# Hyena projection weights, constants and the first diagonal made in the filter stage of a hybrid layer; modulation and square sums respread

## The chip, the cores and the metric

The program runs on the 8 cores of one Trainium2 chip, the same program on each with its own part of the tokens. A time is the device time in microseconds (us) of the slowest core. Each core has five engines: TensorE (PE, with its weight loads PEld), VectorE (DVE), ScalarE (ACT), GpSimd (POOL) and SyncE (SP, which issues DMAs here). ACT issues DMAs too, on a queue of its own. "kc x2" and the like in rows are counts.

## The reference, cut to what matters

One layer of a diffusion backbone: 2048 tokens of 1024 channels, a normalized and modulated input `h`, a neighbourhood attention and a Hyena branch side by side, then a gated ConvFFN. The change lies in the Hyena branch.

```python
sh_mix, sc_mix, ... = adaln(c, w_mod, b_mod, 6)
h = rmsnorm(x, norm_mix_pre) * (1 + sc_mix) + sh_mix
hy = h @ w_in[hyena columns] + b_in
x0, x1, v = split(dwconv(hy, conv_w, conv_b), 3)      # 3 taps along the tokens
k = hyena_filter(...)                                 # small MLP with sines, times exp(-t*|decay|)
k = k / sum(|k|)
y_hy = x0 * (fft_conv(x1 * v, k) + (x1 * v) * skip)
```

## The kernel before, in words

The program is a row of stages, each a block of five instruction streams (one for each engine) that ends with a barrier; within a block all order comes from semaphores that the code sets by hand. Three stages matter here.

**Filter stage** (`filter_phase`, L150 to L543). Two small layers with sines (PE L320, DVE L493 to L499, ACT L407 to L413), then 32 tiles of the filter, two for each of 16 steps `t` (L355 to L371 on PE). Tile `n` is one matmul on PE (L333), an exponential on ACT (`decays`, L430), a product on DVE into `kc` (L516), its magnitude on ACT (L436) and a sum over tiles on POOL into `ksum` (L293). From step 2 on DVE picks, for its core, between the two tiles of a step (`ksel`, L521 and L527), and ACT stores `ksel` to HBM (L446, 256 KB). `ksel` has two buffers, so the pick of step `t` waits until the store of step `t-2` has landed (`kc_stored`, L520).

Other work is threaded through the 32 tiles:
- four groups of the modulation row (`modulation`, PE L309, ACT L398) stand before the tiles, two of them after the second layer; a flip of the row into columns follows tile 6 (L363, DVE L506);
- squares of the first 512 tokens, 8 chunks, on ACT (`square`, L386 and L390) at the tiles 10, 12, ... 24, added up on POOL (L298) one tile later. The squares have two buffers `sq`, so `square(k)` waits for `x_used`, the sum of chunk `k-2`;
- squares of the core's own window, 8 chunks `xl` (ACT L394, PE L351), from tile 12 on, with two load buffers.

SP's own order is: weights of the layers, `w_mod` in 8 pieces of 1 MB, the first 512 tokens (`load_tokens(0)`, 2 MB), the eight `xl` chunks (each waits for a free buffer), the second 512 tokens (`load_tokens(1)`, 2 MB), and at the end the first two weight chunks of the next stage, 512 KB each, into the tile `u` that the stage no longer reads (L276, after 26 and 28 magnitudes). SP waits for all of these before the stage can end.

**Hyena input stage** (`hyena_input_phase`, L543 to L844). It multiplies `h`, in 4 groups of 512 tokens, by 8 weight chunks of 128 columns. Each product takes three matmuls, because weights and activations are split into a high and a low part (L134 to L136). The weights are split by ACT (`split_hi`, L1187) and POOL (`split_lo`, L1192), the activations by ACT (`high`, L674) and DVE (`scale` L734, `low` L739). For group 0 the first two chunks are multiplied together, k by k, as the low parts come (`OUTER`, L647 to L654); the other 30 products follow one after the other. Six of the eight weight chunks are loaded at this stage's start (L595). In each of groups 0 to 2 the squares of the next group are taken (ACT L688, POOL L615) and summed by PE (L628) after chunk 4. ACT and DVE apply the 3 taps and multiply; `own_tokens` (L753) gathers this core's own 258 tokens, three steps for each of the 4 channel chunks in the last group.

**Hyena stage** (`hyena_phase`). It begins with loads; DVE waits there for `x_own` before its first long work (L1078).

## Time and profile before

| what | us |
|---|---|
| median of 3 runs | 1097.05 |
| lowest, highest | 1095.08, 1103.11 |
| the profiled execution | 1101.96 |
| its span, on the slowest core (7) | 1100.2 |
| spans of the 8 cores | 1077.4 to 1100.2 |

The profile is of one execution; all its times count from the span's start on core 7. The profiled execution has 1.8 us around its span. A row gives start, duration, engine, line, operation, output and inputs, and in brackets how long the engine was idle before it and what ended that.

### The profile page before, as it was taken

To read this page: it belongs to the slowest core of one execution; us is meant where nothing else is said; L and a number is where in the kernel's file an instruction comes from. 1 tells how busy PE (TensorE), PEld (TensorE's weight loads), DVE (VectorE), ACT (ScalarE), POOL (GpSimd) and SP (SyncE) were. 2 spreads that over 40 slices of the span, in tenths; PEclk is the share of its full clock that TensorE was granted. 3 is DMA by queue.
4 is the path that set the end of the run, shared out by engine and by line. 5 is a ranking of instruction groups with operands and counts; after the bars stand their busy time and mean duration, and the time that the engine had idled before them with its cause. 6 is when DMAs were issued, how large, how long until landed. Compare 5 with 4: busy or idle time off the path is not lost. (4 is left out here: it accounts for less than half of the span.)

```text
span 1100.2 us, 13233 instructions; the slowest of 8 cores (1077.4 to 1100.2 us)
## 1 busy us (share of the span) xinstructions
PE 916.9 (83%) x5014; PEld 732.0 (67%) x5014; DVE 733.0 (67%) x1004; ACT 412.9 (38%) x677; POOL 470.6 (43%) x243
## 2 busy tenths in 40 slices
PE   5876578999995899987697996699678499997995
PEld 1122256888883666665597995378578389997995
DVE  5675676868763599996686777567572558987003
ACT  0366653433311332210432104135433366665332
POOL 0056745203000067783123203423365459887682
PEclk9996678999997999998799997589898799999898
DMA  6934570300003433120947774012453146665461
GB/s 169 283 133 132 186 202 1 77 1 1 1 1 102 144 115 115 57 77 20 289 129 205 204 224 123 21 55 76 122 166 96 58 129 181 187 176 171 136 188 42
DMA packets 54664, 131.87 MB, mean 120 GB/s; under 512 B 6269, under 2 KB 12037, under 8 KB 54535
## 3 DMA queue, kind: packets, MB, share of 16 engines
q1 hardware_dynamic: 48551, 118.15, 36.7%
q10 hardware_dynamic: 6050, 12.87, 3.9%
q8 instruction: 40, 0.66, 0.3%
q14 instruction: 23, 0.19, 0.1%
HBM read 122.48 MB, written 5.77 MB: 117 GB/s over the span
## 5 line engine op out<-in xcount | busy, mean ns | idle before, releaser
L1192 POOL TENSOR_TENSOR ring_w_lo<-ring_w_raw,ring_w_hi 128x1024 fp32r<-128x1024 f32 x80 | 194.2, 2437 | 83.3 <-ACT ring_w_hi L1187 83.0
L1187 ACT ACTIVATE ring_w_hi<-ring_w_raw 128x1024 fp32r<-128x1024 f32 x80 | 84.4, 1057 | 83.9 <-DMA ring_w_raw<-in_w_up 38.5
L134 PE MATMUL up_acc<-ffn_hi,ring_w_hi 128*128 128x258 f32 x352 | 100.9, 287 | 8.1 <-DVE ffn_lo L2172 5.6
L134 PE MATMUL hyin_acc<-hyin_act_hi,hyin_w_hi 128*128 128x512 f32 x256 | 103.4, 404 | 4.1 <-DVE hyin_act_lo L739 2.8
L135 PE MATMUL hyin_acc<-hyin_act_lo,hyin_w_hi 128*128 128x512 f32 x256 | 101.3, 396 | 0.0
L136 PE MATMUL hyin_acc<-hyin_act_hi,hyin_w_lo 128*128 128x512 f32 x256 | 101.3, 396 | 0.0
L136 PE MATMUL up_acc<-ffn_hi,ring_w_lo 128*128 128x258 f32 x352 | 100.6, 286 | 0.0
L135 PE MATMUL up_acc<-ffn_lo,ring_w_hi 128*128 128x258 f32 x352 | 100.1, 284 | 0.0
L975 PE MATMUL hy_own<-hy_x_own,hy_w_own 128*128 128x260 f32 x320 | 75.1, 390 | 3.0 <-ACT hy_x_own L1053 2.9
L293 POOL TENSOR_TENSOR filt_ksum<-filt_ksum,filt_kabs 128x512 f32<-128x512 f32 x32 | 43.9, 1371 | 78.4 <-ACT filt_kabs L436 77.1
L975 PEld LDWEIGHTS hy_own<-hy_x_own,hy_w_own 128*128 128x128 f32 x320 | 61.7, 194 | 21.0 <-issue 7.7
L134 PEld LDWEIGHTS up_acc<-ffn_hi,ring_w_hi 128*128 128x128 f32 x352 | 67.5, 192 | 9.2 <-issue 6.3
L135 PEld LDWEIGHTS up_acc<-ffn_lo,ring_w_hi 128*128 128x128 f32 x352 | 67.6, 192 | 0.0
L136 PEld LDWEIGHTS up_acc<-ffn_hi,ring_w_lo 128*128 128x128 f32 x352 | 67.5, 192 | 0.0
L134 PEld LDWEIGHTS hyin_acc<-hyin_act_hi,hyin_w_hi 128*128 128x128 f32 x256 | 49.2, 192 | 17.8 <-DVE hyin_act_lo L739 4.1
L1192 POOL TENSOR_TENSOR loc_w_lo<-loc_w_raw,loc_w_hi 128x1024 fp32r<-128x1024 f32 x12 | 29.5, 2460 | 66.7 <-ACT loc_w_hi L1187 66.7
L615 POOL TENSOR_TENSOR hyin_xsum<-hyin_xsum,hyin_sq 128x512 f32<-128x512 f32 x21 | 27.9, 1326 | 68.1 <-ACT hyin_sq L688 65.8
L134 PE MATMUL down_acc<-hid_hi,ring_w_hi 128*128 128x256 f32 x176 | 51.1, 291 | 6.2 <-PEq L122 6.2
L135 PEld LDWEIGHTS hyin_acc<-hyin_act_lo,hyin_w_hi 128*128 128x128 f32 x256 | 49.1, 192 | 10.7 <-issue 0.7
L136 PEld LDWEIGHTS hyin_acc<-hyin_act_hi,hyin_w_lo 128*128 128x128 f32 x256 | 49.0, 192 | 10.6
L1495 DVE SCALAR_TENSOR_TENSOR loc_wm_and_sum<-loc_wm_and_sum,cond 128x512 f32<-128x512 f32 x56 | 46.3, 827 | 14.5 <-DMA loc_wm_and_sum<-in_w_mod 9.8
L1100 DVE TENSOR_TENSOR hy_prod<-hy_spec_u,hy_spec_k 128x1024 f32<-128x1024 f32 x28 | 53.4, 1962 | 0.8
(394 smaller groups left out, 2572.1 us busy)
## 6 DMA issues: line engine op xcount, KB each, us to landing
ring_w_raw<-in_w_up SPq DMA_DIRECT2D x44, 512.0 KB, 3.6
loc_wm_and_sum<-in_w_mod SPq DMA_DIRECT2D x64, 256.0 KB, 4.4
ring_w_raw<-in_w_down SPq DMA_DIRECT2D x22, 512.0 KB, 3.7
hy_w_own<-in_w_in SPq DMA_DIRECT2D x20, 512.0 KB, 3.9
filt_wm<-in_w_mod SPq DMA_DIRECT2D x8, 1024.0 KB, 15.6
ring_w_raw<-in_w_merge SPq DMA_DIRECT2D x14, 512.0 KB, 3.8
hy_kc<-scratch_kc SPq DMA_DIRECT2D x9, 512.0 KB, 4.7
att_bias<-in_rpb SPq DMA_DIRECT2D x16, 288.0 KB, 2.9
```

The lines of the kernel that those rows point to most:

```text
L134: nc.tensor.matmul(out, w_hi, x_hi, start=first, stop=False)
L135: nc.tensor.matmul(out, w_hi, x_lo, start=False, stop=False)
L136: return nc.tensor.matmul(out, w_lo, x_hi, start=False, stop=last)
L293: nc.gpsimd.tensor_tensor(ksum[:, :], ksum[:, :], kabs[:, n % KABS, :], ALU.add).then_inc(ksum_done, 1)
L615: nc.gpsimd.tensor_tensor(xsum[:, :], xsum[:, :], sq[:, k % 2, :], ALU.add).then_inc(x_used, 1)
L975: last = nc.tensor.matmul(own[:, j % QB, 0:NQ], w_own[:, j % WQ, k, :], x_own[:, k, :], start=(k == 0), stop=(k == KD - 1))
L1100: tt(prod[:, i % 2, n, :], flat(us[:, a, :]), flat(ks[:, b, :]), ALU.mult).then_inc(prods, 1)
L1187: self.nc.scalar.activation(self.hi[:, slot, :, :], self.raw[:, slot, :, :] if there is None else there, ACT.Copy).then_inc(self.hi_done, 1)
L1192: self.nc.gpsimd.tensor_tensor(self.lo[:, slot, :, :], self.raw[:, slot, :, :] if there is None else there, self.hi[:, slot, :, :].bitcast ...
L1495: nc.vector.scalar_tensor_tensor(out, wm[:, n % WM, :], core.cond[:, kk, 0:1], out, ALU.mult, ALU.add).then_inc(mod_step, 1)
```

## The change

Weights: SP loads all eight hyena weight chunks in the filter stage, into the four rows of `u`, once the sine layers no longer use it; the next stage loads none. Sums: the squares get four buffers (`SQ`), the window chunks three (`XL`), and the window's squares start two tiles later on ACT and four later on PE. Modulation: groups 2 and 3 are multiplied after tiles 6 and 10, the flip after tile 14. Constants: the four tap constants, the modulation columns, the reciprocal root of the first group and its diagonal matrix are made in the filter stage. In the input stage ACT splits one weight chunk after each `high` of group 0, squares go two by two behind chunks 0 to 3, the reciprocal of the window's roots moves from the first group to the stage's end, and the last group's own-token steps (12 of them) move to the start of the hyena stage.

Numbers and places:

```diff
-FIRST = 2
+FIRST = 8
...
     def first_weights(self, c):
-        return self.u[:, 0, ds(KD * P * c, KD * P)].rearrange("p (k c) -> p k c", c=P)
+        return self.u[:, c // 2, ds(KD * P * (c % 2), KD * P)].rearrange("p (k c) -> p k c", c=P)
...
-    WM, XL, KABS, LAG = 4, 2, 4, 3
+    WM, XL, KABS, LAG, SQ = 4, 3, 4, 3, 4
...
-        MEAN_AT, FLIP_AT, LOCAL_AT = 28, 6, 12
+        MOD_AT = {6: 2, 10: 3}
+        MEAN_AT, FLIP_AT, LOCAL_AT = 28, 14, 14
```

SP, filter stage:

```diff
             load_tokens(1)
+            sp.wait_ge(layer, 4)
+            for c in range(2):
+                sp.wait_ge(moved[c], 16)
             for c in range(FIRST):
-                sp.wait_ge(kabs_done, 2 * N_T - 6 + 2 * c)
                 sp.dma_start(core.first_weights(c), d["w_in"][U0 + c]).then_inc(next_x, 16)
```

PE, filter stage:

```diff
-            for g in range(2, GROUPS):
-                modulation(g)
...
                 tile(n)
+                if n in MOD_AT:
+                    modulation(MOD_AT[n])
...
-                if n % 2 == 0 and 0 <= (n - LOCAL_AT) // 2 < KD:
-                    local_squares((n - LOCAL_AT) // 2)
+                if n % 2 == 0 and 0 <= (n - LOCAL_AT - 2) // 2 < KD:
+                    local_squares((n - LOCAL_AT - 2) // 2)
```

ACT, filter stage:

```diff
-                if k >= 3:
-                    act.wait_ge(x_used, k - 1)
-                nc.scalar.activation(sq[:, k % 2, :], core.x_group[:, 0, k, :], ACT.Square).then_inc(x_sq, 1)
+                if k > SQ:
+                    act.wait_ge(x_used, k - SQ + 1)
+                nc.scalar.activation(sq[:, k % SQ, :], core.x_group[:, 0, k, :], ACT.Square).then_inc(x_sq, 1)
...
-            modulation(2)
             act.wait_ge(ready, 3)
...
-                if n == 1:
-                    modulation(GROUPS - 1)
+                if n - 2 in MOD_AT:
+                    modulation(MOD_AT[n - 2])
```

DVE, filter stage, behind the last tile:

```diff
             nc.vector.reciprocal(rs[:, :], rs[:, :]).then_inc(rs_done, 1)
+            dve.wait_ge(rs_done, 1)
+            for m in range(PER):
+                nc.vector.tensor_scalar(diag[:, ds(P * m, P)], core.ident[:, :], rs[:, m:m + 1], None, ALU.mult).then_inc(diag_done, 1)
```

The input stage, its squares and SP:

```diff
-    SQ_AT, MEAN_AT, SPREAD_AT = (0, 1), 4, 5
+    SQ_AT, MEAN_AT, SPREAD_AT = (0, 1, 2, 3), 4, 5
...
-            for c in range(FIRST, CHUNKS):
-                ring.load(sp, c, d["w_in"][U0 + c])
```

The input stage, ACT:

```diff
             for k in range(KD):
                 high(0, k)
-                if k == 0:
-                    ring.split_hi(act, 1, core.first_weights(1))
-            for c in range(FIRST, CHUNKS):
-                ring.split_hi(act, c)
-            act.wait_ge(consts, 5)
+                if k + 1 < FIRST:
+                    ring.split_hi(act, k + 1, core.first_weights(k + 1))
...
                 act.wait_ge(mm_done, j + 1)
+                if g == 0 and not second:
+                    act.wait_ge(ring.ready, c + 2)
```

The input stage, DVE (own tokens, and the stage's end):

```diff
-                for j in range(2 * g - 1 if g else 0, 2 * g + 1 if g < GROUPS - 1 else BLOCKS):
+                for j in range(2 * g - 1 if g else 0, 2 * g + 1):
...
-            nc.vector.reciprocal(core.rs[:, :], core.rs[:, :]).then_inc(own_rs_done, 1)
...
-            dve.wait_ge(own_step, BLOCKS * KH)
+            nc.vector.reciprocal(core.rs[:, :], core.rs[:, :]).then_inc(own_rs_done, 1)
             dve.wait_ge(own_rs_done, 1)
```

The hyena stage, DVE, ahead of its wait for `x_own`:

```diff
+            for n, j in enumerate(range(BLOCKS - 3, BLOCKS)):
+                for q in range(KH):
+                    if n:
+                        dve.wait_ge(own_step, KH * (n - 1) + q + 1)
+                    nc.vector.scalar_tensor_tensor(u_own[:, q, :], u[:, q, ds(BLK * j, LOCAL)], core.corec[:, OWN_BLK + j:OWN_BLK + j + 1], u_own[:, q, :],
+                                                   ALU.mult, ALU.add).then_inc(own_step, 1)
```

On PE, between the second layer and the window's first squares, the order before is this (`filt_ps_s` holds the modulation row, `filt_ps_h` the layers and then the tiles):

```order
L309 MATMUL filt_ps_s<-filt_wm,cond 2x512 x8
L320 MATMUL filt_ps_h<-u,filt_w 128x512 x2
L309 MATMUL filt_ps_s<-filt_wm,cond 2x512 x16
L333 MATMUL filt_ps_h<-filt_w,filt_sines 128x512 x7
L363 MATMUL filt_ps_m<-ident,filt_mod_row 128x2 x16
L333 MATMUL filt_ps_h<-filt_w,filt_sines 128x512 x6
L351 MATMUL filt_ps_n<-filt_xl,mean 32x416 x2
```

And in the changed kernel:

```order
L313 MATMUL filt_ps_s<-filt_wm,cond 2x512 x8
L324 MATMUL filt_ps_h<-u,filt_w 128x512 x2
L337 MATMUL filt_ps_h<-filt_w,filt_sines 128x512 x7
L313 MATMUL filt_ps_s<-filt_wm,cond 2x512 x8
L337 MATMUL filt_ps_h<-filt_w,filt_sines 128x512 x4
L313 MATMUL filt_ps_s<-filt_wm,cond 2x512 x8
L337 MATMUL filt_ps_h<-filt_w,filt_sines 128x512 x4
L366 MATMUL filt_ps_m<-ident,filt_mod_row 128x2 x16
L337 MATMUL filt_ps_h<-filt_w,filt_sines 128x512 x2
L352 MATMUL filt_ps_n<-filt_xl,mean 32x416 x2
```

The 16 modulation matmuls that stood ahead of tile 0 now stand behind tiles 6 and 10.

On SP, from the last window chunk of the filter stage to the token loads of the input stage, before (`u` is where the weights go, `x_group` the tokens):

```order
L247 DMA filt_xl<-in_xw 128x832
L248 DMA filt_xl<-in_ctx 128x256
L253 DMA x_group<-in_x 128x4x512 x2
L276 DMA u<-in_w_in 128x1024 x2
L540 UNCONDITIONAL_BRANCH
L595 UNCONDITIONAL_BRANCH
L1180 DMA hyin_w_raw<-in_w_in 128x1024 x6
L602 DMA x_group<-in_x 128x512 x16
```

And in the changed kernel:

```order
L249 DMA filt_xl<-in_xw 128x832
L250 DMA filt_xl<-in_ctx 128x256
L255 DMA x_group<-in_x 128x4x512 x2
L280 DMA u<-in_w_in 128x1024 x8
L567 UNCONDITIONAL_BRANCH
L622 UNCONDITIONAL_BRANCH
L627 DMA x_group<-in_x 128x512 x16
```

Six weight loads moved from behind the stage's barrier (the two branches) to ahead of it, still behind the last window chunk and the second tokens.

On ACT, at the start of the input stage, before (`hyin_w_hi` is a split of weights, `hyin_act_hi` a high part of activations, `hyin_carry` the first step behind a product):

```order
L1187 ACTIVATE hyin_w_hi<-u 128x1024
L674 ACTIVATE hyin_act_hi<-x_group,hyin_col 128x512
L1187 ACTIVATE hyin_w_hi<-u 128x1024
L674 ACTIVATE hyin_act_hi<-x_group,hyin_col 128x512 x7
L1187 ACTIVATE hyin_w_hi<-hyin_w_raw 128x1024 x6
L704 ACTIVATE hyin_carry<-hyin_acc 128x2
```

And in the changed kernel, the last of eight such pairs:

```order
L697 ACTIVATE hyin_act_hi<-x_group,norm_col 128x512
L1196 ACTIVATE hyin_w_hi<-u 128x1024
L697 ACTIVATE hyin_act_hi<-x_group,norm_col 128x512
L1196 ACTIVATE hyin_w_hi<-u 128x1024
L697 ACTIVATE hyin_act_hi<-x_group,norm_col 128x512
L726 ACTIVATE hyin_carry<-hyin_acc 128x2
```

The six later splits stood behind all high parts; now each stands between two of them.

## Rows read from the trace of the kernel before

**Rows 1.** Waits, first 150 us: who waited for whom: us in total, times, longest.

```profile
ACT filt_sq L390 <- POOL filt_xsum L298: 13.5, 5, 3.0
```

**Rows 2.** DVE's timeline, the 32 tiles (tiles 4, 16, 23, picks, end).

```profile
65.56 1.29 DVE L516 TENSOR_TENSOR filt_kc<-filt_ps_h,filt_dec 128x512 f32<-128x512 f32 x2 [1.58 <-DMA scratch_kc<-filt_kc]
...
88.70 0.68 DVE L516 TENSOR_TENSOR filt_kc<-filt_ps_h,filt_dec 128x512 f32<-128x512 f32 x1
...
111.49 0.69 DVE L516 TENSOR_TENSOR filt_kc<-filt_ps_h,filt_dec 128x512 f32<-128x512 f32 x1 [3.27 <-ACT filt_dec L430]
118.81 1.37 DVE L521 TENSOR_SCALAR filt_ksel<-filt_kc,corec 128x512 f32<-128x512 f32 x1 [6.63 <-DMA scratch_kc<-filt_ksel]
...
122.20 1.44 DVE L521 TENSOR_SCALAR filt_ksel<-filt_kc,corec 128x512 f32<-128x512 f32 x1
...
126.55 1.40 DVE L521 TENSOR_SCALAR filt_ksel<-filt_kc,corec 128x512 f32<-128x512 f32 x1
...
136.93 0.15 DVE L529 TENSOR_SCALAR rs_first<-filt_ps_m 128x4 f32<-128x4 f32 x1
```

**Rows 3.** ACT's timeline, end of the second layer, and one waiting square.

```profile
48.90 1.06 ACT L411 ACTIVATE filt_sines<-u 64x1024 f32<-64x1024 f32 x1
...
103.35 0.63 ACT L390 ACTIVATE filt_sq<-x_group 128x512 f32<-128x512 f32 x1 [2.60 <-POOL filt_xsum L298]
```

**Rows 4.** SP's timeline: second tokens, and the input stage's weights.

```profile
108.83 0.93 SPq L253 DMA_DIRECT2D x_group<-in_x  x2
...
141.35 3.08 SPq L1180 DMA_DIRECT2D hyin_w_raw<-in_w_in  x6
```

**Rows 5.** DMA issues in stretches 109.9:111, 120:121.5, 40:42, 108:110: KB each, us to landing.

```profile
scratch_kc<-filt_ksel ACTq DMA_DIRECT2D x1, 256.0 KB, 8.7
...
scratch_kc<-filt_ksel ACTq DMA_DIRECT2D x1, 256.0 KB, 2.0
...
filt_sines<-u ACTq DMA_DIRECT2D x1, 256.0 KB, 10.9
...
x_group<-in_x SPq DMA_DIRECT2D x2, 1024.0 KB, 10.0
```

**Rows 6.** Busy us by stretch, then granted clock, DMA share, GB/s.

```profile
110.00:120.00 10.00, 6.22 (x15) 1.43 (x16) 1.88 (x2) 7.38 (x11) 5.01 (x4) 0.67 0.97 293
...
141.00:150.00 9.00, 4.12 (x6) 1.76 (x7) 6.28 (x13) 3.98 (x5) 4.91 (x3) 0.50 0.83 229
```

**Rows 7.** Timelines of PE, POOL and DVE in the input stage, group 0.

```profile
146.98 0.80 PE L134 MATMUL hyin_acc<-hyin_act_hi,hyin_w_hi 128*128 128x512 f32 x1 [2.52 <-DVE hyin_act_lo L739]
...
182.10 1.87 PE L628 MATMUL hyin_ms<-mean,hyin_xsum 128*128 128x1 f32 x8 [3.87 <-POOL hyin_xsum L615]
...
147.16 2.36 POOL L1192 TENSOR_TENSOR hyin_w_lo<-u,hyin_w_hi 128x1024 fp32r<-128x1024 f32 x1 [2.32 <-ACT hyin_w_hi L1187]
157.80 14.20 POOL L1192 TENSOR_TENSOR hyin_w_lo<-hyin_w_raw,hyin_w_hi 128x1024 fp32r<-128x1024 f32 x6 [8.28 <-ACT hyin_w_hi L1187]
...
147.74 2.33 DVE L739 SCALAR_TENSOR_TENSOR hyin_act_lo<-x_group,hyin_col,hyin_act_hi 128x512 fp32r<-128x512 f32 x1 [0.15 <-ACT hyin_act_hi L674]
...
150.65 0.74 DVE L739 SCALAR_TENSOR_TENSOR hyin_act_lo<-x_group,hyin_col,hyin_act_hi 128x512 fp32r<-128x512 f32 x1
```

**Rows 8.** ACT's timeline: first steps behind products, one after the stall, two later.

```profile
191.41 0.17 ACT L704 ACTIVATE hyin_carry<-hyin_acc 128x2 f32<-128x2 f32 x1 [4.08 <-PE hyin_acc L136]
...
220.08 0.17 ACT L704 ACTIVATE hyin_carry<-hyin_acc 128x2 f32<-128x2 f32 x1 [0.55 <-PE hyin_acc L136]
...
225.52 0.17 ACT L704 ACTIVATE hyin_carry<-hyin_acc 128x2 f32<-128x2 f32 x1 [4.59 <-PE hyin_acc L136]
```

**Rows 9.** DVE: end of the input stage, start of the hyena stage, the reciprocal.

```profile
342.55 1.53 DVE L753 SCALAR_TENSOR_TENSOR u_own<-u,corec,u_own 128x258 f32<-128x258 f32 x3
...
363.54 3.25 DVE L1078 SCALAR_TENSOR_TENSOR hy_x_own<-hy_x_own,hy_col,hy_own 128x260 f32<-128x260 f32 x8 [17.88 <-DMA hy_x_own<-in_xw]
...
L782 DVE RECIPROCAL rs<-rs 128x512 f32<-128x512 f32 x1 | 3.3, 3341 | 0.0
```

More of the change, by code:

```diff
@@ L154, in filter_phase @@
 def filter_phase(nc, core):
-    d = core.d
+    d, vec, col = core.d, core.vec, core.norm_col
     half, quarter = SEQ, SEQ // 2
@@ L194, in filter_phase @@
         ksum = sb("ksum", [P, D_HYENA])
-        sq, xsum = sb("sq", [P, 2, BANK]), sb("xsum", [P, BANK])
+        sq, xsum = sb("sq", [P, SQ, BANK]), sb("xsum", [P, BANK])
         xl = sb("xl", [P, XL, WIN + CTX])
-        rs = core.rs_first
+        rs, diag = sb("rs", [P, PER]), core.diag_first
         ps_h = ps("ps_h", [P, half])
@@ L462, in _ @@
                     local_square((n + 1 - LOCAL_AT) // 2)
+            act.wait_ge(eps_added, 1)
+            nc.scalar.activation(rs[:, :], rs[:, :], ACT.Sqrt).then_inc(rooted, 1)
             for t in range((2 * N_T + LAG - 6) // 2 + 1, N_T):
@@ L465, in _ @@
             act.wait_ge(eps_added, 2)
-            nc.scalar.activation(rs[:, :], rs[:, :], ACT.Sqrt).then_inc(rooted, 1)
             nc.scalar.activation(core.rs[:, :], core.rs[:, :], ACT.Sqrt).then_inc(rooted, 1)
@@ L480, in chain @@
                 dve.wait_ge(wrap, done[0])
+            tt = nc.vector.tensor_tensor
+            const, b_in = core.const, vec[:, VEC["b_in"] + U0:VEC["b_in"] + U0 + 2 * KH]
+            per_chunk = lambda name: vec[:, VEC[name]:VEC[name] + 2 * KH]
             dve.memset(w3[FILTER_HIDDEN:, :], 0.0).then_inc(zeroed, 1)
+            tt(const[:, 0, :], per_chunk("hy_w0"), per_chunk("hy_w1"), ALU.add).then_inc(consts, 1)
+            tt(const[:, 1, :], per_chunk("hy_w0"), b_in, ALU.mult)
+            tt(const[:, 2, :], per_chunk("hy_w2"), b_in, ALU.mult)
+            dve.wait_ge(consts, 1)
+            tt(const[:, 0, :], const[:, 0, :], per_chunk("hy_w2"), ALU.add).then_inc(consts, 1)
+            dve.wait_ge(consts, 2)
+            tt(const[:, 0, :], const[:, 0, :], b_in, ALU.mult).then_inc(consts, 1)
+            dve.wait_ge(consts, 3)
+            tt(const[:, 0, :], const[:, 0, :], per_chunk("hy_b"), ALU.add).then_inc(consts, 1)
+            dve.wait_ge(consts, 4)
+            tt(const[:, 3, :], const[:, 0, :], const[:, 2, :], ALU.subtract)
             dve.memset(sines[FILTER_HIDDEN:, :, :], 1.0).then_inc(ready, 1)
@@ L709, in _ @@
                 if c in SQ_AT:
-                    for k in range(KD // 2 * SQ_AT.index(c), KD // 2 * SQ_AT.index(c) + KD // 2):
+                    for k in range(2 * SQ_AT.index(c), 2 * SQ_AT.index(c) + 2):
                         square(g + 1, k)
@@ L720, in _ @@
         def _(dve):
-            mod, tt = core.mod, nc.vector.tensor_tensor
-            per_chunk = lambda name: vec[:, VEC[name]:VEC[name] + CHUNKS]
+            tt = nc.vector.tensor_tensor
             taps = lambda name, c: vec[:, VEC[name] + c:VEC[name] + c + 1]
-            b_in = vec[:, VEC["b_in"] + U0:VEC["b_in"] + U0 + CHUNKS]
             def diagonal(g, src):
@@ L755, in own_tokens @@
                     last_of[q] = made[0]
-            diagonal(0, core.rs_first)
-            nc.vector.tensor_scalar(col[:, 2, :], mod[:, SC_MIX:SC_MIX + KD, 0], 1.0, None, ALU.add).then_inc(cols, 1)
-            nc.vector.tensor_copy(col[:, 1, :], mod[:, SH_MIX:SH_MIX + KD, 0]).then_inc(cols, 1)
-            dve.wait_ge(cols, 2)
-            tt(col[:, 0, :], col[:, 2, :], vec[:, VEC["mix_pre"]:VEC["mix_pre"] + KD], ALU.mult).then_inc(cols, 1)
-            dve.wait_ge(cols, 3)
             dve.wait_ge(spread, 1)
```

51 lines of the change are left out of this document (25 added, 26 removed).

## The prediction

> **What bounds the kernel now.** The last chain belongs to the down projection, far behind the change, so what counts is how much sooner the hyena stage can start. Between two barriers every stage starts when the slowest engine of the stage before is through; I therefore read the waits of the first 150 us, then the timelines of the engines that they name, then the DMA views.
>
> In the filter stage the one wait that repeats is ACT's, for a square buffer: 13.5 us in 5 times [rows 1]. Its place in ACT's order makes it costly. `square(k+2)` stands right behind the magnitude that POOL needs before it can add chunk `k`, so ACT stands still for POOL's two sums, 2.60 us [rows 3], and the exponentials behind it come late, for which DVE waits in turn (3.27 us at tile 23) [rows 2]. The tiles 16 to 23 start at 88.70 and 111.49, 22.8 us for 3.5 steps of two tiles, 6.5 us a step. Where no square waits, a step takes 126.55 - 122.20 = 4.35 us [rows 2].
>
> Right after, DVE waits 6.63 us for a store of `ksel` [rows 2]. That store took 8.7 us to land, where the same store takes 2.0 us on a quiet queue, and it was in flight beside the two 1 MB token loads that SP issued at 108.83 [rows 4, 5]. In that stretch the DMA engines were 97% busy, at 293 GB/s [rows 6]. So loads and stores already collide in this stage, and the change puts more loads exactly there.
>
> In the input stage PE begins at 146.98, 5.6 us behind the barrier (141.35, where SP issues its first weights). From there on it is almost always busy. Its only long stop is 3.87 us at 182.10, for the square sums of POOL [rows 4, 7], because POOL first had six weight splits to do (157.80 to 172.00) [rows 7].
>
> **The change part by part.** All steps go against the profiled execution, 1101.96 us (span 1100.2 us). It stands 4.9 us above the median 1097.05; I take the difference that I work out off the median.
>
> *Start of the tiles.* The second layer ends at 48.90 + 1.06 = 49.96 [rows 3]. With the 16 modulation matmuls gone from ahead of the tiles, these can start some 8 us sooner than before. But tile 4 waits for the first stores (65.56, released by a DMA) [rows 2], and those, issued at about 54.5 (an estimate: some five exponentials behind 49.96), now fall into the first loads. A transfer of the same size on ACT's queue took 10.9 us in that stretch, and 8.7 us in the later one [rows 5]: landing at 63.2 to 65.4. I take a gain of 2 us (bounds: 0, and 65.56 - 54.5 - 2.0 = 9 us if the stores land as on a quiet queue). The two modulation groups then lie in the wait for these stores and under DVE's work of the tiles 7 to 10, of which PE can be four ahead; I cost them at nothing, and if PE's clock has fallen by then, they cost about 3 us of that gain.
>
> *Squares with four buffers.* The wait goes: 3.5 steps x (6.5 - 4.35) = 7.6 us. What is late next is POOL and DVE together, in the same 4.35 us. The modulation columns add four tiny DVE operations, 0.6 us. The constants at the stage's start lie before DVE has a first layer to work on: nothing.
>
> *Loads.* With no collision the barrier would come at 141.35 - 2 - 7.6 - 6.6 + 0.6 = 125.7. But SP's order puts the weights behind the last window chunk and the second tokens, whose issue hangs on the tile loop. Before, they went out at 108.83, about tile 22 [rows 4]. Tile 22 is now due at 88.70 - 2 + 0.6 + 3 x 4.35 = 100.4, so the loads start near 101.5. From then on 0.56 MB of window, 2.10 MB of tokens, 8 x 0.524 = 4.19 MB of weights and five stores of 0.26 MB have to pass: 8.16 MB. At 293 GB/s [rows 6] that is 27.8 us; with 2.0 us for the last landing [rows 5] the loads end at 131.3. SP waits for them, so the barrier comes at about 132.5: 8.9 us sooner than before, 6.8 us later than the tiles alone would allow. With stores of 8.7 us, two in flight, a step takes about (8.7 + 0.3 + 2.9) / 2 = 6 us under the loads; four such steps end the tiles near 126, and the 4.4 us behind them (136.93 to 141.35 before) [rows 2, 4] end just under the loads. Bounds: the loads one fifth faster, 127.9; and the stores held until the loads are through, about 142 (a rival below).
>
> The Trainium skill puts the limit of HBM for one core at about 358 GB/s (DMA: Bandwidth & Descriptors, Specifications). By that figure, an estimate, the loads would take 22.8 us and the barrier come 5 us earlier; the trace's 97% busy stretch shows 293, so I stay with that.
>
> *Input stage, group 0.* The diagonal is ready, so the first sum goes out about 0.8 us sooner. But POOL's eight splits now follow one another from the start, since ACT feeds them one after each high part; before, it did the last six after DVE's low parts. A low part has two inputs in SBUF. The one that met a split, at 147.74, took 2.33 us and ended just behind the split (147.16 + 2.36); alone it takes 0.74 [rows 7]. So from then on they meet at each turn: DVE waits out a split, 14.20 / 6 = 2.37 us [rows 7]. Whether POOL then waits for the low part too, no row shows: a turn takes 2.37 us if it doesn't, 2.37 + about 0.7 if it does. I take 3.0, since the low part has to read the same memory between two splits. Counted from the barrier: first low part by 4.6, second behind split 1 by 8.0, six more turns to 26.1, and six matmuls at the lower clock of this stretch, 0.50 granted [rows 6]. A matmul takes 5.44 / 24 = 0.23 us in a later product (225.52 - 220.08 = 5.44 us) [rows 8], so twice that, 2.7 us: 28.8. Before, products 0 and 1 ended three products of 5.44 us ahead of PE's stop at 178.2 [rows 7, 8], at 161.9 or 20.5 us behind the barrier. That is a loss of 8.3 us. It buys that POOL has done its splits 26 us behind the barrier, not 30.6, and that the squares come two by two: the stop of 3.87 goes, half of its sums (1.87 us at the lower clock), and what the product behind it lost, which ended at 191.41 after 7.4 us instead of 5.44 [rows 7, 8]: 3.87 + 0.9 + 2.0 = 6.8 us back. Net +1.5 us (bounds: -0.8 - 6.8 = -7.6 if splits and low parts don't meet, -2.5 if POOL is never held, +4 if PE's clock stays down behind the loop).
>
> *End of the input stage.* The last own-token steps go, 1.53 us; a reciprocal of 512 columns comes behind the last product, 3.34 us [rows 9]. PE is done by then, so nothing covers it: +1.8 us (bounds: 0 and 3.3). The 12 own-token steps, 12 x 0.51 = 6.1 us, go into DVE's wait of 17.88 us for `x_own` [rows 9]: nothing; without that cover they would cost those 6.1 us.
>
> Sum: -8.9 + 1.5 + 1.8 = -5.6 us: 1096.4 for the profiled execution, 1091.4 for the median, 0.5% faster.
>
> **The rivals.**
>
> *Transfers and splits get along.* Stores land soon beside the loads, the loads move a fifth faster (barrier at 127.9), and DVE's low parts slip in between the splits: -13.4 - 7.6 + 1.8 = -19 us, 1078; with one of the two only, 1082 to 1087. For it: the 293 GB/s is a mean over 10 us that hold the start of the loads too. Against it: the rows of 8.7 and 2.33 us. 
>
> *Stores wait out the loads (slower).* The store of 8.7 us landed about when the 2 MB of tokens did (10.0 us) [rows 5]. If stores land only when all loads are through, the pick of step 13 waits until 131.3; three steps without POOL's help against them (6.5 us) and 4.4 us behind make the barrier 142.2: +0.8 + 1.5 + 1.8 = +4 us, 1101. It decides from stores of some 20 us on; with PE at the lower clock beyond the loop it reaches 1105.
>
> *The step stays at 6.5 us.* Something else than the square buffers holds the tiles, such as POOL's sums with DVE between them: the loads start 7.6 us later, -1.3 + 1.5 + 1.8 = +2 us, 1099. For it: the 4.35 us come from steps without squares on ACT, so no row shows a step with squares and without the wait.
>
> **How the numbers follow.** The forecast gets 0.55 (its own range 1086 to 1096), the first rival 0.26, the slower one 0.12, the unchanged step 0.07. About 1% is what a measurement tells from no change: below 1086.1 and above 1108.0. The first rival lies mostly below, and so does the low end of the forecast: 0.32 faster. Above lie parts of the slower rival with a clock that stays down, and of the unchanged step: 0.07. The rest, 0.61, is within 1%. The range goes from 1079 to 1101.
>
> **What would show it.** Right: no idle of ACT ahead of the squares; stores under the loads of 8 to 10 us; the eight weights landing last before the barrier at about 132; low parts of some 2.3 us in group 0; no stop of PE ahead of its first square sums; 3.3 us of reciprocal between the last product and the next stage. Wrong: a barrier before 128 or after 138, or low parts of 0.74 us beside splits.

## The result, and the profile after

The changed kernel took 1091.29 us in the median of 18 runs (1081.71 to 1140.72), the kernel before 1097.37 beside it on the same chip. The ratio is 0.9905, interval 0.9878 to 0.9933: some 10.4 us less, between 7.4 and 13.4. Both medians hold executions in which the cores of one die ran at a lower clock, and the ratios leave these out, so the two numbers differ; for the same reason the lengths of the input stage below are those of cores 4 to 7, the die on which the clock fell less. The time is inside the predicted range and the gain just inside the 1% that counts as no change, but it is nearly twice the 5.6 us of the forecast.

The profiled execution took 1093.0 us, its span 1091.2 us on core 1. Marks of the profiled executions, medians over the cores (lowest to highest in brackets):

| mark, us | before | after |
|---|---|---|
| first tile product on DVE | 58.3 (56.5 to 60.8) | 52.0 (50.8 to 52.6) |
| filter stage's end (POOL's first instruction behind the barrier) | 139.6 (138.1 to 142.9) | 131.3 (129.7 to 132.0) |
| first sums taken by ACT, behind that end | 23.6 | 24.1 |
| hyena stage's start, behind that end | 203.7 | 202.9 |
| hyena stage's start | 343.1 | 334.2 |
| tile 4 on DVE | 63.7 | 61.6 |
| tile 16 on DVE | 85.6 | 89.2 |

So 8.3 of the 8.9 us are won before the filter stage ends. Four profiles of kernels whose filter stage is that of the changed one ended it at 131.3, 130.7, 130.6 and 130.0; less than that spread isn't told from nothing below.

The waits of the first 131 us on core 1 (us in total, times, longest) have no row of ACT for a square buffer any more, where [rows 1] had 13.5 us. These are left:

```profile
ACT filt_kabs L438 <- DVE filt_kc L541: 13.8, 8, 3.4
...
DVE filt_kc L541 <- PE filt_ps_h L337: 10.8, 6, 4.4
...
DVE filt_ksel L546 <- DMA scratch_kc<-filt_ksel: 5.5, 3, 2.9
```

DVE's timeline on core 1, from tile 4 to the stage's end; it answers to [rows 2]:

```profile
61.95 1.31 DVE L541 TENSOR_TENSOR filt_kc<-filt_ps_h,filt_dec 128x512 f32<-128x512 f32 x2 [4.46 <-DMA scratch_kc<-filt_kc]
...
78.36 0.69 DVE L541 TENSOR_TENSOR filt_kc<-filt_ps_h,filt_dec 128x512 f32<-128x512 f32 x1 [3.22 <-PE filt_ps_h L337]
...
87.56 0.18 DVE L523 TENSOR_TENSOR mod<-filt_ps_m,vec 128x32 f32<-128x32 f32 x1
87.77 1.02 DVE L527 TENSOR_SCALAR norm_col<-mod 128x8 f32<-128x8 f32 x1
88.71 0.16 DVE L528 COPY norm_col<-mod 128x8 f32<-128x8 f32 x1
88.83 1.19 DVE L530 TENSOR_TENSOR norm_col<-norm_col,vec 128x8 f32<-128x8 f32 x1
89.94 1.27 DVE L541 TENSOR_TENSOR filt_kc<-filt_ps_h,filt_dec 128x512 f32<-128x512 f32 x2
...
102.38 1.27 DVE L541 TENSOR_TENSOR filt_kc<-filt_ps_h,filt_dec 128x512 f32<-128x512 f32 x2
...
106.88 1.27 DVE L541 TENSOR_TENSOR filt_kc<-filt_ps_h,filt_dec 128x512 f32<-128x512 f32 x2
111.06 1.18 DVE L546 TENSOR_SCALAR filt_ksel<-filt_kc,corec 128x512 f32<-128x512 f32 x1 [2.90 <-DMA scratch_kc<-filt_ksel]
...
121.58 0.49 DVE L546 TENSOR_SCALAR filt_ksel<-filt_kc,corec 128x512 f32<-128x512 f32 x1 [1.92 <-DMA scratch_kc<-filt_ksel]
...
130.36 0.18 DVE L562 RECIPROCAL rnorm<-filt_ps_n 128x4 f32<-128x4 f32 x1 [0.90 <-PE filt_ps_n L379]
```

Tile 4 waits for the first stores and starts 2.1 us earlier in the median of the cores (63.7 before, 61.6 after): 4.6 earlier on core 0, not at all on core 4 (61.45 before, 61.58 after). By tile 16 the lead has turned into a lag of 3.6 us (85.6 before, 89.2 after): tile 11 waits 3.22 us for PE, which has modulation group 3 in front of it, and the columns take 2.2 us. Then come steps of 4.5 us (102.38 to 106.88) with the squares in them, and at the end three waits for stores (2.90, 1.92 and 0.72 us). The last thing to end on DVE is `rnorm`, 130.36. From tile 16 to the stage's end it is 54.0 us before and 41.9 after: all that the stage wins, it wins there.

SP's timeline and, below it, the DMA issues from 104 to 126 us (KB each, median us to landing) answer to [rows 4] and [rows 5]; the window from 110 to 120 us to [rows 6].

```profile
101.51 0.93 SPq L255 DMA_DIRECT2D x_group<-in_x  x2
102.55 7.21 SPq L280 DMA_DIRECT2D u<-in_w_in  x8
```

```profile
u<-in_w_in SPq DMA_DIRECT2D x6, 512.0 KB, 17.9
scratch_kc<-filt_ksel ACTq DMA_DIRECT2D x4, 256.0 KB, 7.3
```

```profile
110.00:120.00 10.00, 4.82 (x12) 2.88 (x12) 7.44 (x8) 4.64 (x8) 9.20 (x7) 0.69 1.01 332
```

The loads start where the forecast put them (101.5). In these 10 us they move at 332 GB/s instead of 293, but over all their time, 101.5 to 130, the DMA queues moved 8.42 MB at 296 GB/s; stores beside them land in 7.3 us.

The input stage on core 1, DVE, then POOL (its first row is the stage's start), PE, and DVE at the stage's end, against [rows 7] and [rows 9]:

```profile
135.54 0.75 DVE L758 SCALAR_TENSOR_TENSOR hyin_act_lo<-x_group,norm_col,hyin_act_hi 128x512 fp32r<-128x512 f32 x1
...
137.11 2.35 DVE L758 SCALAR_TENSOR_TENSOR hyin_act_lo<-x_group,norm_col,hyin_act_hi 128x512 fp32r<-128x512 f32 x1 [0.15 <-ACT hyin_act_hi L697]
...
140.04 1.83 DVE L758 SCALAR_TENSOR_TENSOR hyin_act_lo<-x_group,norm_col,hyin_act_hi 128x512 fp32r<-128x512 f32 x1
...
131.64 0.20 POOL L631 MEMSET hyin_all_ones<- 128x128 f32 x1 [4.78 <-POOLq L122]
136.54 17.63 POOL L1201 TENSOR_TENSOR hyin_w_lo<-u,hyin_w_hi 128x1024 fp32r<-128x1024 f32 x7 [1.39 <-ACT hyin_w_hi L1196]
...
172.60 0.95 PE L651 MATMUL hyin_ms<-mean,hyin_xsum 128*128 128x1 f32 x8
...
330.10 3.35 DVE L842 RECIPROCAL rs<-rs 128x512 f32<-128x512 f32 x1
```

The low parts take 1.83 to 2.35 us beside POOL's splits, PE no longer stops before its first square sums (0.95 us, no idle in front), and the reciprocal lies open at the end.

### The profile page after: what moved, and what is told of

Same layout as the page of the kernel before. It is cut to its first block and busy times, and to the rows that moved or that the text cites. A ratio compares the mean times of both kernels' runs of the same rounds, so it can differ in the third digit from the quotient of the medians.

```text
span 1091.2 us, 13228 instructions; the slowest of 8 cores (1073.5 to 1091.2 us)
## 1 busy us (share of the span) xinstructions
PE 916.3 (84%) x5014; PEld 738.0 (68%) x5014; DVE 743.7 (68%) x1004; ACT 411.4 (38%) x677; POOL 475.4 (44%) x243
## 5 line engine op out<-in xcount | busy, mean ns | idle before, releaser
L1201 POOL TENSOR_TENSOR loc_w_lo<-loc_w_raw,loc_w_hi 128x1024 fp32r<-128x1024 f32 x12 | 31.7, 2648 | 66.8 <-ACT loc_w_hi L1196 66.8
L136 PEld LDWEIGHTS hyin_acc<-hyin_act_hi,hyin_w_lo 128*128 128x128 f32 x256 | 48.8, 191 | 10.4
```

Of the source, the lines that this page charges most:

```text
L136: return nc.tensor.matmul(out, w_lo, x_hi, start=False, stop=last)
L1201: self.nc.gpsimd.tensor_tensor(self.lo[:, slot, :, :], self.raw[:, slot, :, :] if there is None else there, self.hi[:, slot, :, :].bitcast ...
```

## The experiments

The kernel before took 1111.3 us (median) on the chip of E1 to E4, 1116.5 on that of E5 to E7, 1123.3 on that of E8 to E10 and 1120.4 on that of E11 and E12. So ratios and marks are compared, not times. No interval for the ratio came out for E1, E5, E6 and E7: there only the medians of all runs are told, and what follows rests on the marks.

**E7: four square buffers alone, in the kernel before.**

```diff
-    WM, XL, KABS, LAG = 4, 2, 4, 3
+    WM, XL, KABS, LAG, SQ = 4, 2, 4, 3, 4
...
-        sq, xsum = sb("sq", [P, 2, BANK]), sb("xsum", [P, BANK])
+        sq, xsum = sb("sq", [P, SQ, BANK]), sb("xsum", [P, BANK])
...
-                if k >= 3:
-                    act.wait_ge(x_used, k - 1)
+                if k > SQ:
+                    act.wait_ge(x_used, k - SQ + 1)
...
```

> The kernel before with four buffers for the squares instead of two, alone; nothing is left out. Theory (two buffers make ScalarE wait for POOL, and that wait is what slows the tiles): ScalarE's waits of 13.5 us go, the double step falls from 6.7 to about 4.5 us, the filter stage ends 6 to 10 us earlier than 139.5 (median of the cores), at 130 to 133, so that this alone brings about what the whole change brought there, ratio 0.991 to 0.995. Rival (the step is also held by what the other parts of the change moved, the third buffer of the local tokens above all): the stage ends under 3 us earlier, ratio 0.997 or more.

The filter stage ended at 126.8 (125.0 to 130.3): 12.8 us earlier than before, 3.2 to 4.5 us earlier than in the four profiles of the whole change's filter stage; 1102.41 us in the median against 1116.47. Some 1.1 us of this is not the buffers': the first tile product came at 57.2 instead of 58.3, and the first square stands at tile 10. Counted from the first tile product the stage is 11.7 us shorter (69.8 instead of 81.5), counted from tile 16 11.3 (42.7 instead of 54.0). DVE's timeline on core 4, in the middle of the loop:

```profile
92.78 1.27 DVE L516 TENSOR_TENSOR filt_kc<-filt_ps_h,filt_dec 128x512 f32<-128x512 f32 x2
...
97.10 1.27 DVE L516 TENSOR_TENSOR filt_kc<-filt_ps_h,filt_dec 128x512 f32<-128x512 f32 x2
...
101.43 1.27 DVE L516 TENSOR_TENSOR filt_kc<-filt_ps_h,filt_dec 128x512 f32<-128x512 f32 x2
106.77 1.24 DVE L521 TENSOR_SCALAR filt_ksel<-filt_kc,corec 128x512 f32<-128x512 f32 x1 [4.07 <-DMA scratch_kc<-filt_ksel]
```

Steps of 4.33 us. The theory holds, and more than it asked for: these buffers bring more than the whole change does in this stage, so its other parts together cost the stage some 2 to 4.5 us. They lie ahead of tile 16, which comes at 84.1 here and at 89.2 in the changed kernel; from there to the stage's end both take about the same, 42.7 and 41.9. The lead lasts: on cores 4 to 7 the hyena stage starts at 328.8 in the median, 15 us sooner than before (343.9) and 5 us sooner than with the whole change (334.1). The wait for a store behind the token loads stays, 4.07 us; it wasn't this wait's doing.

**E2: two square buffers in the changed kernel.** The only edit is `SQ = 2`.

> The changed kernel with two buffers for the squares instead of four (the wait of the kernel before); nothing is left out. Theory (the prediction's term of 7.6 us): ScalarE waits for POOL ahead of the squares again, 5 times and some 13 us in all, the double step of the tiles goes from 4.5 to about 6.5 us between tiles 16 and 24, and the filter stage ends 5 to 8 us later, at 137 to 139, 1097 to 1099 in all. Rival (POOL's own adds set the step, the squares' wait only shows it): the waits come back, the end moves by under 2 us.

The stage ended at 143.5, 12.2 us later, beyond the 5 to 8 us expected; ratio to the kernel before 1.006 (1.0032 to 1.0088). The waits from 60 to 143 us on core 4 show the old row again, and DVE's timeline there the old step:

```profile
ACT filt_sq L393 <- POOL filt_xsum L302: 13.5, 5, 3.0
...
DVE filt_ksel L546 <- DMA scratch_kc<-filt_ksel: 12.4, 4, 5.8
```

```profile
94.30 0.69 DVE L541 TENSOR_TENSOR filt_kc<-filt_ps_h,filt_dec 128x512 f32<-128x512 f32 x1 [3.33 <-ACT filt_dec L432]
...
100.97 0.69 DVE L541 TENSOR_TENSOR filt_kc<-filt_ps_h,filt_dec 128x512 f32<-128x512 f32 x1 [3.27 <-ACT filt_dec L432]
...
107.65 0.69 DVE L541 TENSOR_TENSOR filt_kc<-filt_ps_h,filt_dec 128x512 f32<-128x512 f32 x1 [3.27 <-ACT filt_dec L432]
```

6.67 us a step, five waits. Added alone or taken out alone, the buffers are worth the same 12 us or so, and without them the rest of the change makes the kernel slightly slower than before, by 0.3 to 0.9%.

**E3: modulation groups 2 and 3 ahead of the tiles again,** on PE as below and on ACT at their old places.

```diff
+            for g in range(2, GROUPS):
+                modulation(g)
             pe.wait_ge(layer, 4)
...
-                if n in MOD_AT:
-                    modulation(MOD_AT[n])
```

> The changed kernel with modulation groups 2 and 3 ahead of the tiles again, on TensorE and ScalarE, all else as changed. Theory (tile 4 waits for the first stores either way, and group 3 inside the loop costs tile 11 a wait of 3.2 us): the first tile starts 4 to 8 us later, tile 4 at 61.5 to 65, tile 11 has no wait, and the filter stage's end is from 3 us earlier to 0.5 us later than 131.6. Rival (the prediction's term): the moved groups are worth 2 us, the end comes 2 us later. Rival B: the start is worth all of its 4 to 8 us and the end comes as much later.

First tile at 56.0 instead of 52.0, tile 4 at 60.0 to 64.5, no wait at tile 11, and the stage's end at 129.4, against 130.0 to 131.3 with the groups inside; ratio to before 0.9919 (0.9888 to 0.9949). DVE's row of the tiles 10 and 11 on core 4, with no idle time in front:

```profile
74.57 1.27 DVE L542 TENSOR_TENSOR filt_kc<-filt_ps_h,filt_dec 128x512 f32<-128x512 f32 x2
```

The theory holds: the move is no gain. By the stage's end it costs 0.6 to 1.9 us, which alone is not clear of the spread of 1.3 us; the tiles show its two halves. With the groups inside, tile 4 comes 2.0 us sooner (61.6 instead of 63.6, medians), and the tiles 4 to 16 take 3.1 to 3.4 us longer (27.4 to 27.6 instead of 24.25).

**E1: the eight weights behind tile 4.**

```diff
-            for k in range(KD):
+            for k in range(XL):
                 load_local(k)
+            sp.wait_ge(layer, 4)
+            sp.wait_ge(kc_done, 5)
...
+            for c in range(FIRST):
+                sp.dma_start(core.first_weights(c), d["w_in"][U0 + c]).then_inc(next_x, 16)
+            for k in range(XL, KD):
+                load_local(k)
```

> The changed kernel with its eight weight loads issued behind tile 4 (about 62 us) instead of behind the last token load (102.55 us); nothing is left out. Theory (the loads delay the last stores, the picks wait for these, POOL's sums behind them): the stores of the last tiles land in 2 to 3 us instead of 7.2 to 8.5, VectorE's waits of 2.9, 1.9 and 0.7 us for stores go, POOL's adds, 2.3 us each with the squares' adds among them, are then the bound, and the filter stage ends 2 to 3 us earlier: 128.5 to 129.5 instead of 131.6, about 1088 in all. Rival A (POOL alone sets the end): the waits go but the stage's end stays within 0.7 us. Rival B (the loads hold up the middle of the loop as much): waits for stores appear at 65 to 85 us and the end stays or moves back by up to 3 us.

End at 128.8, 1.2 to 2.4 us earlier (1104.64 against 1111.30 in the median). DVE's timeline, and the DMA issues from 110 to 129 us, on core 4:

```profile
74.99 0.49 DVE L549 TENSOR_SCALAR filt_ksel<-filt_kc,corec 128x512 f32<-128x512 f32 x1 [3.23 <-DMA scratch_kc<-filt_ksel]
```

```profile
scratch_kc<-filt_ksel ACTq DMA_DIRECT2D x4, 256.0 KB, 2.0
```

The late stores land in 2.0 us, as the theory had it. But a wait of 3.23 us turns up at 75 us (rival B), and the pick behind the tokens still waits 2.96: DVE's waits for `ksel` stores are 6.9 us in all, not less than the 5.5 of before the edit. The new wait costs little here because it lies where tile 11 waited for the modulation (0.15 us now instead of 3.22). From tile 16 to the stage's end it is 39.8 us instead of 41.9. So the loads' place is worth about 2 us, and the expectation was right in the sum, wrong in that the waits would go.

**E5: six weights at the start of the input stage, into the same place in `u`.** On SP, then on ACT in group 0:

```diff
+            for c in range(2, FIRST):
+                sp.dma_start(core.first_weights(c), d["w_in"][U0 + c]).then_inc(ring.come[c], 16)
...
-                if k + 1 < FIRST:
-                    ring.split_hi(act, k + 1, core.first_weights(k + 1))
+                if k == 0:
+                    ring.split_hi(act, 1, core.first_weights(1))
+            for c in range(2, FIRST):
+                act.wait_ge(ring.come[c], 16)
+                ring.split_hi(act, c, core.first_weights(c))
```

> The changed kernel with six of its eight weights loaded at the start of the input stage again, their splits behind the first group's high parts as in the kernel before; constants, diagonal, squares and modulation as changed; nothing is left out. Theory (the early weights cost the filter stage 2 to 4 us and win back the input stage's 3.9 us stop): the filter stage ends at 127.5 to 129.5 instead of 131.3 (median of the cores), the first sums come 20.5 to 23.6 us behind that end instead of 24.1, TensorE stops for 3 to 4 us at its first mean square again, and the hyena stage starts within 2 us of the changed kernel's, so that the total stays within 2 us. Rival A (the prediction's account, in which the collision of loads with the loop's end costs nothing of its own once the squares don't wait): the filter stage's end stays within 1 us and the total is 2 to 4 us longer. Rival B: the early weights are what the change is worth, and the total goes back by 6 us or more.

End at 128.1 (127.3 to 129.2), as expected. First sums 20.1 us behind it, 4.0 earlier than in the changed kernel. The stop was only 0.79 us, and the hyena stage started 200.8 us behind the end instead of 202.9: on cores 4 to 7 at 328.1 to 330.0, in the changed kernel at 332.8 to 334.9 (1102.93 us against 1116.47). The theory was right on the filter stage and wrong on the stop and on the start of the hyena stage; rivals A and B fall. DVE and PE on core 4:

```profile
135.67 0.74 DVE L763 SCALAR_TENSOR_TENSOR hyin_act_lo<-x_group,norm_col,hyin_act_hi 128x512 fp32r<-128x512 f32 x1
...
165.98 1.05 PE L653 MATMUL hyin_ms<-mean,hyin_xsum 128*128 128x1 f32 x8 [0.79 <-POOL hyin_xsum L640]
```

In that run PE came late to its square sums: its granted clock was 0.81 from 146 to 158 us. In E9 it was 1.00 there, and the stop was longer; E9's 199.0 us below, with the 3.5 us of E4 added, would be 202.5 (an estimate), so most of the 2.1 us by which the stage is shorter here hangs on that clock. Loading the six weights early thus costs the filter stage about 2 to 2.5 us (from tile 16 to the end 39.7 us, 41.9 in the changed kernel), and in the input stage buys nothing that lasts.

**E6: POOL's splits from the third on behind the low parts.**

```diff
             for c in range(FIRST):
+                if c >= OUTER:
+                    pool.wait_ge(act_lo_done, min(KD, KD - 2 + c - OUTER))
                 ring.split_lo(pool, c, core.first_weights(c))
```

> The changed kernel with POOL's splits from the third weight on held back: the third until six of the first group's low parts are done, the fourth until seven, the others until eight; nothing is left out. Theory (POOL's splits slow VectorE's low parts down, 0.74 us alone and 1.83 to 2.35 us beside a split, and TensorE waits for the low parts): five of the eight low parts take 0.75 us, the first sums come 20.5 to 21.5 us behind the filter stage's end instead of 24.1, TensorE waits up to 2.4 us for the third weight's low half, and the input stage is 1 to 3 us shorter than 202.9. Rival A (TensorE at half clock sets the pace there, the low parts wait for nobody): the low parts get short and the first sums come within 0.5 us of 24.1. Rival B (what is won is waited for later): the first sums come earlier, but TensorE stops by as much for the third weight or at the first mean square, whose sums POOL now adds later, and the stage stays within 0.7 us.

First sums 19.4 to 20.1 us behind the stage's end instead of 24.1, no stop at the square sums (0.95 us, no idle), stage 200.4 instead of 202.9; 1106.16 us against 1116.47. DVE and PE on core 4:

```profile
140.09 0.74 DVE L760 SCALAR_TENSOR_TENSOR hyin_act_lo<-x_group,norm_col,hyin_act_hi 128x512 fp32r<-128x512 f32 x1
...
169.56 0.95 PE L653 MATMUL hyin_ms<-mean,hyin_xsum 128*128 128x1 f32 x8
```

The theory holds: POOL's splits slowed the low parts and these held PE. Of some 4 us won there, 2.5 last to the stage's end. The wait for the third weight that the theory expected did not come: PE has no idle time between its second step (139.01) and the square sums. What is missing goes with the clock: it was 0.81 here from 150 to 162 us, with 47 matmuls in these 12 us, where E9 at 1.00 did 55 in as long a stretch; the 8 that are missing are some 1.8 us (an estimate, at 0.23 us each).

**E4: the reciprocal in a pause of DVE in group 1.**

```diff
                 conv(j)
+                if g == 1 and c == CHUNKS - 2:
+                    nc.vector.reciprocal(core.rs[:, :], core.rs[:, :]).then_inc(own_rs_done, 1)
...
-            nc.vector.reciprocal(core.rs[:, :], core.rs[:, :]).then_inc(own_rs_done, 1)
             dve.wait_ge(own_rs_done, 1)
```

> The changed kernel with the 3.35 us reciprocal of the own tokens' rows moved from the end of the input stage into a pause of VectorE in its second group of tokens. Theory (the prediction's tail: the reciprocal lies open at the end): the hyena stage starts 3.3 us earlier behind the filter stage's end (199.6 instead of 202.9 us), the total falls by about 3.3 us to 1088. Rival (what follows waits for transfers that were issued by then): the hyena stage starts earlier, its wait for the own tokens grows by as much, and the total stays within 1 us.

```profile
241.41 3.35 DVE L830 RECIPROCAL rs<-rs 128x512 f32<-128x512 f32 x1
```

The stage took 199.45 instead of 202.93: 3.5 us, and the ratio was 0.9859 (0.9812 to 0.9906). The wait for `x_own` didn't grow (8.5 to 13.5 us, after 10.7 to 13.9). The theory holds by these marks; the interval of the ratio still overlaps that of the changed kernel.

**E8 and E9: combinations.** E8 joins E1, E3, E4 and E6; E9 joins E3, E4 and E5. E10 is the changed kernel on the same chip.

> The changed kernel with four of its places altered together: the eight weights loaded behind tile 4, modulation groups 2 and 3 ahead of the tiles, POOL's splits held back behind the first group's low parts, and the reciprocal of the own tokens' rows in a pause of the second group; nothing is left out. Theory (the four effects add): the filter stage ends 2.4 and 1.9 us earlier, at about 127.0 (median of the cores), the input stage is 2.5 and 3.5 us shorter, 197 instead of 202.9, the hyena stage starts at about 324 instead of 334.2, and the total is some 10 us below the changed kernel's on the same chip. Rival (two of them buy the same time): the sum is 5 us or less.

> The changed kernel with six weights loaded at the start of the input stage again, modulation groups 2 and 3 ahead of the tiles, and the reciprocal in a pause of the second group; nothing is left out. Theory (the four square buffers are the gain, the early weights and the moved groups cost): the filter stage ends 3.2 and 1.9 us earlier, at about 126.2, the input stage takes 200.8 - 3.5 = 197.3, the hyena stage starts at about 323.5, as early as with the weights loaded in the middle of the loop, and the total is some 10 us below the changed kernel's on the same chip. Rival (early weights are needed for the short input stage): the hyena stage starts 3 us or more later than in the run with the weights loaded behind tile 4.

> The changed kernel as it is, on the same chip as the two combinations, as their measure. Both theories: filter stage's end at 131.3 (median of the cores), hyena stage 202.9 behind it, ratio to the kernel before 0.988 to 0.993.

E8: filter stage 130.3, input stage 197.0, hyena stage at 326.7, ratio 0.9812 (0.9719 to 0.9904). E9: 126.7, 199.0, 325.6, ratio 0.9815 (0.9737 to 0.9893). E10: 130.7, 202.9, 333.6, ratio 0.9968 (0.9879 to 1.0058). So E9's hyena stage starts 8 us sooner than the changed kernel's, not 10. In E8 the filter stage's gains did not add: a pick at 78.16 waits 4.62 us for its store behind the weights (core 4), and with the modulation out of the loop nothing else waits there:

```profile
78.16 0.49 DVE L550 TENSOR_SCALAR filt_ksel<-filt_kc,corec 128x512 f32<-128x512 f32 x1 [4.62 <-DMA scratch_kc<-filt_ksel]
```

E9's input stage was 1.7 us longer than expected. PE's timeline around the first square sums on core 6, where the stop was longest:

```profile
166.34 1.87 PE L654 MATMUL hyin_ms<-mean,hyin_xsum 128*128 128x1 f32 x8 [2.94 <-POOL hyin_xsum L641]
168.07 0.77 PE L134 MATMUL hyin_acc<-hyin_act_hi,hyin_w_hi 128*128 128x512 f32 x1
168.64 0.63 PE L135 MATMUL hyin_acc<-hyin_act_lo,hyin_w_hi 128*128 128x512 f32 x1
```

The stop of [rows 7] is back, with PE at the lower clock behind it. On the other cores it was 1.9 to 2.1 us, and the granted clock fell behind it too, to 0.76 to 0.84 from 42 to 46 us behind the stage's start. This made the next test.

**E11: POOL adds the squares ahead of its last two splits.** E12 is E9 again, on the same chip.

```diff
-            for c in range(FIRST):
+            for c in range(FIRST - 2):
                 ring.split_lo(pool, c, core.first_weights(c))
             for g in range(1, GROUPS):
+                if g == 2:
+                    for c in range(FIRST - 2, FIRST):
+                        ring.split_lo(pool, c, core.first_weights(c))
```

> The combination with the late weights, and POOL adds the second group's squares ahead of the splits of the seventh and eighth weight, which TensorE needs 11 us later; nothing is left out. Theory (TensorE's stop of 2.94 us at the first mean square, and its half clock behind the stop, 1.87 us instead of 1.05 for the same eight products, are what the late weights still cost): the stop goes, the clock stays at 1.00 there, the input stage takes 194 to 196 us instead of 198.97, the hyena stage starts at about 322. Rival A (TensorE then waits as long for the seventh weight's low half): the stage stays within 1 us of 198.97. Rival B (the clock falls for another reason than the stop): the stop goes, 3 us are won, and the same products still take 1.87 us.

> The combination with the late weights once more, on the same chip as its measure. Both theories: filter stage's end at 126.7 (median of the cores), hyena stage 198.9 behind it, or 200.8 - 3.5 = 197.3 where the stop at the first mean square stays under 1 us; ratio to the kernel before 0.975 to 0.988.

```profile
164.72 0.95 PE L657 MATMUL hyin_ms<-mean,hyin_xsum 128*128 128x1 f32 x8
165.53 0.48 PE L134 MATMUL hyin_acc<-hyin_act_hi,hyin_w_hi 128*128 128x512 f32 x1
165.84 0.39 PE L135 MATMUL hyin_acc<-hyin_act_lo,hyin_w_hi 128*128 128x512 f32 x1
```

No stop on core 6, and the stage took 194.4 us against 199.0 in E12: 4.5 us for a stop of 1.8 to 3.2 us. The theory holds, rivals A and B fall. The hyena stage started at 322.2 against 325.6. The whole times don't tell the two apart: ratios 0.9706 (0.9613 to 0.9799) and, for E12, 0.9672 (0.9616 to 0.9727). Every combination is faster than the kernel before, by some 1% or more even at the upper end of its interval. Against the changed kernel on one chip, E9's interval still touches E10's, so that gain rests on the marks: 8 us at the hyena stage's start.

## Why the prediction was right, and where it was not

The class and the time came out. Of the sum, the reciprocal and PE's stop have the right size; the filter stage came out by errors that cancel, which is luck, and the loss in the k-loop was put at twice its size. That last error, 4.1 us, accounts for the difference between the forecast's 5.6 us and the 8.9 us at the hyena stage's start.

- **Squares.** The mechanism was right, the size was not: 7.6 us forecast, 11.3 to 12.8 alone (E7), 12.2 taken out (E2). The step that failed is "3.5 steps x (6.5 - 4.35)": it counts the tiles 16 to 23 alone and lets the rest vanish in the wait for the store. There are five waits; five steps of 6.67 - 4.33 are 11.7 us, and a wait for the store comes behind them with and without the squares' wait (6.63 us before, 4.07 in E7). The 13.5 us of [rows 1] was the better estimate. The tiles 16 to 24 alone give more, 32.0 us before and 17.3 in E7, and behind tile 24 E7 is 3.4 us longer; what takes that back was not tried.
- **Start of the tiles.** Forecast a gain of 2 us, and tile 4 came 2.1 us earlier in the median. But the groups in the loop and the columns took more than that back. "I cost them at nothing" is the step that failed; the 3 us named for the other case is what was paid (3.22 at tile 11, 3.1 to 3.4 from tile 4 to 16 by E3), and the columns cost 2.2 us, not 0.6, because two of the tiny operations took 1.02 and 1.19 us. The move is a net loss of some 1.2 us (E3), and together with the columns tile 16 comes 3.6 us later than before.
- **Loads.** They began at 101.5 as forecast, moved at 296 GB/s over all their time (293 forecast), and were through when DVE was: the last weight, issued behind 108.5, landed 20.6 us later. That SP's wait for them alone sets the barrier is not what the trace shows, since DVE's chain ended at 130.5. Their price in this stage is 1 to 3 us (E1, E5), not the 6.8 by which the barrier was to lie behind the tiles. With the squares at 12.8 and the middles of the rest, 139.6 - 12.8 + 1.2 + 2.5 = 130.5 for the stage, or 131.6 with 11.7, where four profiles have 130.0 to 131.3: the barrier came near 132.5 by errors that cancel.
- **First group of the input stage.** A loss of 8.3 us forecast for the k-loop; PE lost 4.1. Its products 0 and 1 end three products of 5.44 us ahead of its square sums: before, 20.5 us behind the barrier, after, 172.60 - 16.3 = 156.3, which is 24.6 us behind 131.64. The step that failed is the turn of 3.0 us at the lower clock: a turn took 17.63 / 7 = 2.52 us, and the clock came up during the loop (granted 0.50 from 132 to 141 us, 0.81 from 141 to 150), where the forecast put six matmuls at 0.50 at its end. E5 and E6, whose splits stand later, have their first sums 4.0 to 4.8 us earlier. ACT's first sums hide most of this loss, 24.1 us against 23.6, because before ACT came to them late: the constants stood behind the low parts beside POOL's splits, and ACT waited 2.52 us for them. Rows of DVE and ACT of the kernel before, core 7:

```profile
157.71 0.16 DVE L775 TENSOR_TENSOR hyin_const<-hyin_const,vec 128x8 f32<-128x8 f32 x1
157.90 2.32 DVE L777 TENSOR_TENSOR hyin_const<-hyin_const,vec 128x8 f32<-128x8 f32 x1
...
164.98 0.17 ACT L704 ACTIVATE hyin_carry<-hyin_acc 128x2 f32<-128x2 f32 x1 [2.52 <-DVE hyin_const L781]
```

  But PE did not wait for those sums: from 149.57 to its stop at 178.2 none of its rows on that core has idle time. So the constants that moved freed ACT 2.5 us sooner, and no run shows that the kernel got faster by it; the forecast, which books nothing for them, stands. In E5, with the splits as before, the first sums come at 20.1, 3.5 us sooner than before, 0.9 of it from the earlier first product (forecast 0.8).
- **PE's stop.** Forecast 6.8 us back, and that is what came. PE reached its square sums 36.4 to 36.9 us behind the barrier before (cores 4 to 7; it then stood still for 3.87 to 4.34) and 40.9 to 41.0 after. From there to the hyena stage it is 167.0 us before and 162.0 after, and with the tail's 1.9 us that makes 6.9. The cores 6 of E9 and E11 agree: 200.3 us with a stop of 2.94, 194.3 without, 6.0 us that are 2.9 of stop, 0.9 of sums and some 2 behind them. The whole stage: +4.2 - 6.9 + 1.9 = -0.8 us, as the table has it (203.7, 202.9).
- **Tail.** Forecast +1.8; measured 3.5 (E4) less the 1.53 of [rows 9]: +1.9. The 12 own-token steps are hidden: `x_own` is reached 18.2 us behind the stage's start on core 1, 18.3 on core 7 before, while DVE's wait for it fell from 17.88 to 12.96 us.
- **The rivals.** That the step stays at 6.5 us is refuted (4.5). Stores that wait out the loads are refuted too: 7.3 us. The first rival fell as well: over all their time the loads moved at 296 GB/s, the stores took 7.3 us instead of 2.0, and the low parts 1.83 to 2.35 us.

## What to carry to other kernels

Price a repeated wait by its total in the list of waits, and let a later wait swallow part of it only if that later wait is set by something that does not move along. Book a gain or a loss on the engine that sets the pace: ACT's first sums moved by 0.5 us and PE's by 4.1, and three operations on 8 columns, 7 us in all, held ACT up and not PE. And take a bundle apart: two more buffers brought some 12 us to the filter stage, the rest cost 2 to 4.5 there, and undoing two of the moves, with one reciprocal put elsewhere, let the hyena stage start 8 us sooner. The two buffers alone, in the kernel before, had it start 5 us sooner than the whole change.

## What was not expected of the hardware

A DVE operation on 128x8 elements, 0.16 us alone, took 2.32 to 2.33 us, as long as one of POOL's splits, while these ran back to back. The Trainium skill (SBUF — State Buffer, SBUF: two separate sides) says that DVE and POOL share a pair of ports as an exclusive lock that is held for the whole instruction, the loser blocked in full. This trace agrees for operations with two inputs in SBUF: the price was set by POOL's instruction and not by the size of DVE's own.

A stop of PE of 2.94 us (core 6, E9) was followed by the lower of the two clocks: the same eight products took 1.87 us where they took 0.95 without a stop and 1.05 behind one of 0.79 us, and the matmuls behind them 0.63 instead of 0.39 us for some 4 us. On this core the stop thus cost 6.0 us, twice its length. On the other cores of E9 the clock fell behind stops of 1.9 to 2.1 us as well. In E8 it stayed at 1.00 behind stops of 0.68 to 0.87 us and fell behind those of 1.0 to 2.0; in E7 it stayed at 1.00 behind stops of 1.1 and 1.3 (cores 7 and 4). So these runs give no single length of a stop behind which it falls.
